# Two stores waited for one stage later, the first tile of three output projections split between ScalarE and VectorE, and the last mLSTM chunk finished by VectorE

## The chip, the cores and the metric

The kernel is one program on one core of a Trainium2 chip. The metric is the device time of that core in microseconds (us), taken as the median of repeated runs. A second kind of record is a profiled execution: every instruction of one execution with its start, its length and, where the profiler can infer it, the instruction that released it.

The engines are TensorE (PE; its weight loads are PEld), VectorE (DVE), ScalarE (ACT), GpSimd (POOL) and SyncE (SP). Here SP does nothing but issue transfers (DMAs). A "q" behind an engine's name means its instruction queue, which also carries branches, waits and DMA issues.

## The reference, cut to what matters

Everything is float32, with a sequence S of 1024 rows and a width D of 1024. Two blocks run one after the other.

```
def first_block(x, ...):
    z = rmsnorm(x, norm_pre_g) @ w_in            # q, k, v, gates, conv parts
    ...                                          # dilated window attention and a gated conv
    y = concat([attn_out, conv_out]) @ w_out
    return x + rmsnorm(y, norm_post_g)

def hybrid_mixer(xn, w_in, b_gate, ..., w_out):
    qk, v, o, i_pre, f_pre, u, sv, gates = split(xn @ w_in)
    qk  = silu(causal_depthwise_conv(qk, conv_w, conv_b))
    h   = mlstm_chunkwise(q, k, v, i_pre + b_i, f_pre + b_f)   # 8 chunks of 128 rows, 4 heads of 256
    y_a = rmsnorm(h, mh_norm_g) * sigmoid(o)
    y_b = gelu(u) * (tril(w_s) @ rmsnorm(gelu(sv)) + b_s)      # spatial gating
    g_a, g_b = split(sigmoid(gates + b_gate))
    return (g_a * y_a + g_b * y_b) @ w_out

def second_block(x, mem, ...):
    x = x + hybrid_mixer(rmsnorm(x), ...)
    x = x + memory_cross_attention(rmsnorm(x), rmsnorm(mem), ...)   # ends in out @ w_xo
    x = x + hierarchical_moe(rmsnorm(x), ...)
    return rmsnorm(x, norm_f_g)
```

## The kernel before

Every float32 matrix product is made of three products of rounded parts. An operand is cut into a high part (rounded by a copy into the fp32r type) and a low part (the operand minus its high part); `products` (L261 to L266) issues high by high, high by low and low by high. So each operand of a matmul has to be rounded and subtracted by some engine before TensorE can use it. Weights go through a `Weights` object: SP loads half a panel (`w_raw`), `round_hi` rounds a chunk of 128x512, `take_lo` subtracts it. `prepare` does both on POOL (L214 and L219, two instructions a chunk), and `before` lets ACT round the chunks of the next panel.

The program is a row of blocks. In a block each engine has its own list of instructions, with semaphores between them, and at a block's end all engines join: no engine starts the next block before the last one has come to the end of this one. The blocks that the change touches, in their order in the program:

- `project_out` with the tag o1, the output projection after the attention. It works in 8 tiles of 128 rows. ACT rounds a tile (L1069, after a wait for a small constant that DVE sets, L1081 and L1113), POOL subtracts (L1019, `split_cols`, semaphore `rest`), TensorE makes the 2 x 8 groups of three products of the tile (L264 to L266, `o_ps`) after its wait for `rest` at L1046, and the norm, the residual and the transpose of the rows follow. The same function runs again as o2 after the mLSTM and as o3 after the memory attention.
- `spatial_gate` (sgu): makes y_b times its gate and stores it in DRAM as 8 tiles, `yb_rows` (L1199). SP then waits until all 8 stores have landed (L1200) and only then comes to the block's end.
- `output_gate` (og): makes the gate that multiplies y_a and stores it as 8 tiles, `og_rows` (L1314), with the same wait by SP at L1315.
- `project_qkv`: projects q, k, v and the input and forget gates of the mLSTM. TensorE first works on the panels (`qkv_ps`) and then on the gates (`if_ps`), whose weights POOL splits (L1419 to L1436) at the head of its list.
- `mlstm`: 8 chunks. For each, DVE divides the numerators (L1773) and inverts the norms (L1784); ACT scales the rows by them (`scale_rows`, L1829, four instructions, one a head); POOL multiplies by the stored gate (L1641) and adds the stored y_b times gate (L1643, semaphore `m_ready`); TensorE transposes the sum (`turn_mixed`, L1690); ACT copies it into the columns of the output projection (`keep_mixed`, L1834). Between chunks POOL prepares the weights of o2 (L214, L219); the last of them stand behind its work on the last chunk. POOL also issues the loads of the gate and of y_b (L1646).

Between `mlstm` and o2, and between o1 and sgu, `retire_semaphores` (L111 to L116) adds a second meeting of the engines that clears semaphores. There is no scheduler: the order on each engine is the order in which its list is written, and an engine works its list strictly from the top.

Of the kernel before, what the change touches and what calls it, by code (L numbers as in the profile page):

```python
# [19 lines left out]
F32 = mybir.dt.float32  # L20
# [3 lines left out]
ALU = mybir.AluOpType  # L24
ACT = mybir.ActivationFunctionType
# [913 lines left out]
def project_out(c, tag, weights, plain, cols, src, dst, gain, hT_lo=None, post_gain=None, next_weights=None, keep=None,  # L939
# [7 lines left out]
    with ExitStack() as s:  # L947
# [15 lines left out]
        rms_ready, scaled, turned = c.sem(f"{tag}_rms"), c.sem(f"{tag}_scaled"), c.sem(f"{tag}_turned")  # L963
        h_hi, h_lo = c.sem(f"{tag}_h_hi"), c.sem(f"{tag}_h_lo")
        taken = h_hi if router else h_lo
        if keep is not None:
# [4 lines left out]
        def tile(buffer, t):  # L971
            return buffer[:, :, t * P:(t + 1) * P]

        with nc.Block() as block:
# [40 lines left out]
            @block.gpsimd  # L1015
            def _(pool):
                for t in range(NT):
                    pool.wait_ge(rounded, t + 1)
                    nc.gpsimd.tensor_tensor(tile(cols, t), tile(plain, t), m_hi[:, t % 2, :, :].bitcast(F32),  # L1019
                                            ALU.subtract).then_inc(rest, 1)  # L1020
                    if next_weights and t >= 1:
                        n = next_weights.pre
                        next_weights.prepare(pool, n * (t - 1) // (NT - 1), n * t // (NT - 1))

            @block.tensor
            def _(pe):
# [18 lines left out]
                for t in range(NT):  # L1045
                    pe.wait_ge(rest, t + 1)  # L1046
                    if t >= 2:
                        pe.wait_ge(y_ready, t - 1)
                    for n in range(2):
                        for k in range(KC):  # L1050
                            ins = products(pe, ps[:, t % 2, n * BANK:(n + 1) * BANK],
                                           (m_hi[:, t % 2, k, :], cols[:, k, t * P:(t + 1) * P]),
                                           (weights.hi(KC * n + k), weights.lo(KC * n + k)), k == 0, k == KC - 1)
                    ins.then_inc(done, 1)
                    if t >= 1:
                        turn(t - 1)
                    if router and t >= 2:
                        score(t - 2)
# [6 lines left out]
            def _(act):  # L1065
# [10 lines left out]
                def take_hi(t):  # L1076
                    act.wait_ge(turned, t + 1)
                    out = tile(plain if router else cols, t)
                    nc.scalar.activation(out, pt[:, :].rearrange("p (k n) -> p k n", k=KC), ACT.Copy).then_inc(h_hi, 1)

                act.wait_ge(eps_ready, 1)  # L1081
                round_hi(0)
                round_hi(1)
                for t in range(NT):
# [12 lines left out]
            def _(dve):  # L1097
# [5 lines left out]
                def scale(t):  # L1103
                    dve.wait_ge(rms_ready, t + 1)
                    c.vstep(dve, nc.vector.reciprocal(ss[:, 5, t:t + 1], ss[:, 4, t:t + 1]))
                    if t >= 1:
                        dve.wait_ge(turned, t)
                        if keep is not None:
                            dve.wait_ge(kept, 16 * t)
                    nc.vector.scalar_tensor_tensor(xs[:, :], x[:, t % 2, :], ss[:, 5, t:t + 1], g[:, :],  # L1110
                                                   ALU.mult, ALU.mult).then_inc(scaled, 1)

                nc.vector.memset(eps[:, :], EPS).then_inc(eps_ready, 1)  # L1113
                dve.wait_ge(g_in, 16 if post_gain is None else 32)
# [51 lines left out]

def spatial_gate(c, weights, hT, yb_dram):

# [6 lines left out]
    with ExitStack() as s:  # L1175
# [15 lines left out]
        gate_ready, mixed, mix_kept = c.sem("sgu_gate_ready"), c.sem("sgu_mixed"), c.sem("sgu_mix_kept")  # L1191
        y_out = c.sem("sgu_y_out")
        with nc.Block() as block:
            @block.sync
            def _(sp):
                weights.load(sp, *halves)
                for t in range(NT):
                    sp.wait_ge(gated, per + NT + t + 1)
                    sp.dma_start(yb_t[t], sv[:, t, :]).then_inc(y_out, 16)  # L1199
                sp.wait_ge(y_out, 16 * NT)  # L1200

# [88 lines left out]

def output_gate(c, weights, hT, og_dram):

# [5 lines left out]
    with ExitStack() as s:  # L1298
# [5 lines left out]
        done, freed = weights.done, weights.freed  # L1304
        bias_in, gate_ready, gated, out = c.sem("og_bias_in"), c.sem("og_gate_ready"), c.sem("og_gated"), c.sem("og_out")
        with nc.Block() as block:
            @block.sync
            def _(sp):
                sp.dma_start(gbias[:, :], io["b_gate_2"][0:D].partition_broadcast(P)).then_inc(bias_in, 16)
                sp.dma_start(gain[:, :], io["mh_norm_g_2"].partition_broadcast(P)).then_inc(bias_in, 16)  # L1310
                weights.load(sp, *halves)
                for t in range(NT):
                    sp.wait_ge(gated, NT + t + 1)
                    sp.dma_start(og_t[t], og[:, t, :]).then_inc(out, 16)  # L1314
                sp.wait_ge(out, 16 * NT)  # L1315

# [10 lines left out]
            def _(act):  # L1327
                gates = 0
                weights.before(act, span.start)
                for g in span:  # L1330
                    i, kind, a, wd, t = groups[g]
# [40 lines left out]

def project_qkv(c, weights, hT, qk_dram, v_dram, maxima, carry, cols, decay):

# [11 lines left out]
    with ExitStack() as s:  # L1386
# [25 lines left out]
        with nc.Block() as block:  # L1412
            @block.sync
            def _(sp):
                weights.load(sp, *halves)
# [47 lines left out]
            def _(act):  # L1463
# [21 lines left out]

                weights.before(act, g0)
                for g in span:
                    i, kind, a, wd, t = groups[g]
# [27 lines left out]
            @block.vector  # L1516
            def _(dve):
                nc.vector.memset(z[:, :, 0:3], 0.0).then_inc(pads, 1)
                dve.wait_ge(small_in, 16 * (TAPS + 1))
# [55 lines left out]
def mlstm(c, qk_dram, v_dram, maxima, carry, cols, decay, og_dram, yb_dram, mT, next_weights):  # L1575
# [5 lines left out]
    with ExitStack() as s:  # L1581
# [29 lines left out]
        with nc.Block() as block:  # L1611
# [20 lines left out]
            def _(pool):  # L1632
# [4 lines left out]
                for t in range(NT):  # L1637
                    m = hh[:, t % 2, :]
                    pool.wait_ge(rows_scaled, t + 1)
                    pool.wait_ge(og_in[t % 2], 16 * (t // 2 + 1))  # L1640
                    c.gstep(pool, nc.gpsimd.tensor_tensor(m, m, og[:, t % 2, :], ALU.mult))  # L1641
                    pool.wait_ge(yb_in, 16 * (t + 1))
                    nc.gpsimd.tensor_tensor(m, m, yb[:, :], ALU.add).then_inc(m_ready, 1)  # L1643
                    if t + 1 < NT:
                        pool.wait_ge(m_ready, t + 1)
                        pool.dma_start(yb[:, :], yb_t[t + 1]).then_inc(yb_in, 16)  # L1646
# [84 lines left out]
            def _(dve):  # L1731
# [48 lines left out]
                def invert_rms(t):  # L1780
# [3 lines left out]
                    nc.vector.reciprocal(ss[:, 2, :], ss[:, 1, :]).then_inc(rstd_ready, 1)  # L1784

                nc.vector.memset(eps[:, :], EPS)
                nc.vector.memset(v[:, :, :, MD:MV], 1.0)
# [5 lines left out]
                for t in range(NT):  # L1793
# [11 lines left out]
                    head(t, 3)  # L1805
                invert_rms(NT - 1)

            @block.scalar
            def _(act):
# [30 lines left out]
                for t in range(NT):  # L1840
# [15 lines left out]
                    if t >= 1:  # L1856
                        keep_mixed(t - 1)
                scale_rows(NT - 1)
                keep_mixed(NT - 1)
# [839 lines left out]
def build(nc, io):  # L2699
# [12 lines left out]
    with ExitStack() as ctx:  # L2712
# [8 lines left out]
        with ExitStack() as late:  # L2721
            with ExitStack() as front:
# [4 lines left out]
                with ExitStack() as left:  # L2727
# [13 lines left out]
                    hT = Halves(cols, hT_lo)  # L2741
                    spatial_gate(c, mixer, hT, yb)
                    output_gate(c, mixer, hT, og)
                    rows = front.enter_context(ExitStack())
# [3 lines left out]
                    decay = rows.enter_context(nc.sbuf_tensor("ml_decays", [P, MH, NT], F32, side="right"))  # L2748
                    project_qkv(c, mixer, hT, qk2, v2, maxima, carry, ml_cols, decay)
                with ExitStack() as left:  # L2750
# [46 lines left out]
```

## Time and profile before

| | |
|---|---|
| time, median of 3 runs | 2865.39 us (2865.11 to 2871.08) |
| profiled execution's own time | 2864.44 us |
| its span, first to last instruction | 2862.6 us |
| mean granted TensorE clock in it | 0.954 of full speed |
| TensorE busy | 2569.6 us, 90% |
| VectorE busy | 1301.8 us, 45% |
| ScalarE busy | 1184.2 us, 41% |
| GpSimd busy | 636.3 us, 22% |

Two lines of the page's timeline, which cuts the span into 40 slices of 71.6 us each and gives the share of each in tenths, are these: TensorE's busy share, and the clock that it was granted.

```
PE   7999968879899999999997879999985999999990
PEclk9999989999999999999998989999986999999995
```

A busy time counts only work, not waits. Where an engine's first instruction after a pause is listed, the bracket at the end of the row tells how long the engine had done nothing and what came last before it could go on. A "PEq L1306" there means TensorE's own queue, at the branch with which it enters the block that begins at that line.

### The profile page before, as it was taken

What the parts mean: (1) busy time and instruction counts of PE and PEld (TensorE: products, weight loads), DVE (VectorE), ACT (ScalarE), POOL (GpSimd) and SP (SyncE); (2) the same over time, 40 slices, a digit from 0 to 9 for tenths busy, and PEclk for the clock granted to TensorE, in tenths of its full rate; (3) what the DMA queues carried; (4) which work ended last, traced back from release to release, by engine and by line L of the source; (5) the groups of instructions that cost most, each with busy time, mean ns of one, the idle gap of its engine ahead of it and who ended that gap; (6) DMA issues with size and microseconds to landing.
All of it is one profiled execution on the core that took longest, in us unless ns stands there. A gap on an engine that the chain in (4) does not pass through costs nothing. (4 is left out here: it accounts for less than half of the span.)

```text
span 2862.6 us, 31024 instructions
## 1 busy us (share of the span) xinstructions
PE 2569.6 (90%) x12104; PEld 2087.6 (73%) x12104; DVE 1301.8 (45%) x1705; ACT 1184.2 (41%) x1709; POOL 636.3 (22%) x524
## 2 busy tenths in 40 slices
PE   7999968879899999999997879999985999999990
PEld 6888856658787878768886757775774888888870
DVE  5530127754213212221545633005226888888884
ACT  4212227764241212222323522234313777777771
POOL 2212203323121213231301552244100111111100
PEclk9999989999999999999998989999986999999995
DMA  5433145522210131132215522441344999999966
GB/s 180 148 128 97 30 112 137 136 77 98 91 59 30 52 110 59 66 98 81 91 50 184 162 96 81 133 155 59 103 167 170 376 379 383 381 379 378 370 243 244
DMA packets 168417, 455.76 MB, mean 159 GB/s; under 512 B 17776, under 2 KB 85392, under 8 KB 155600
## 3 DMA queue, kind: packets, MB, share of 16 engines
q1 hardware_dynamic: 119008, 386.82, 37.7%
q10 hardware_dynamic: 36480, 39.86, 4.0%
q0 software_dynamic: 12784, 27.11, 2.7%
q8 instruction: 97, 1.59, 0.2%
q14 instruction: 48, 0.39, 0.0%
HBM read 389.23 MB, written 82.31 MB: 165 GB/s over the span
## 5 line engine op out<-in xcount | busy, mean ns | idle before, releaser
L2579 DVE TENSOR_TENSOR ex_w_lo<-ex_w,ex_w_hi 128x2048 fp32r<-128x2048 f32 x198 | 448.0, 2290 | 83.9 <-ACT ex_w_hi L2523 82.0
L2523 ACT ACTIVATE ex_w_hi<-ex_w 128x2048 fp32r<-128x2048 f32 x198 | 378.8, 1914 | 53.1 <-PEq L2133 26.4
L219 POOL TENSOR_TENSOR p_w_lo<-w_raw,p_w_hi 128x512 fp32r<-128x512 f32 (+1 forms) x154 | 197.3, 1313 | 631.8 <-ACT p_w_hi L239 608.1
L219 POOL TENSOR_TENSOR p_w_lo_rest<-w_raw,p_w_hi_rest 128x512 fp32r<-128x512 f32 x94 | 122.9, 1342 | 274.9 <-ACT p_w_hi_rest L239 274.9
L264 PE MATMUL o_ps<-o_w_hi,o_m_hi 128*128 128x512 f32 x384 | 154.5, 402 | 19.8 <-POOL split_cols L1019 19.8
L266 PE MATMUL o_ps<-o_w_hi,split_cols 128*128 128x512 f32 x384 | 152.7, 398 | 0.0
L265 PE MATMUL o_ps<-o_w_lo,o_m_hi 128*128 128x512 f32 x384 | 152.6, 397 | 0.0
L264 PE MATMUL p_ps<-p_w_hi,hT_hi 128*128 128x512 f32 (+1 forms) x320 | 120.9, 378 | 0.0
L266 PE MATMUL p_ps<-p_w_hi,hT_lo 128*128 128x512 f32 (+1 forms) x320 | 118.4, 370 | 0.0
L265 PE MATMUL p_ps<-p_w_lo,hT_hi 128*128 128x512 f32 (+1 forms) x320 | 118.1, 369 | 0.0
L239 ACT ACTIVATE p_w_hi<-w_raw 128x512 fp32r<-128x512 f32 (+1 forms) x133 | 74.6, 600 | 103.4 <-DMA w_raw<-w_in 29.8
L2392 POOL DMA_INDIRECT ex_x<-xn_rows,slot_token x33 | 36.2, 1097 | 362.0 <-PE ex_px L2437 327.0
L264 PE MATMUL ex_pa<-ex_w_hi,ex_xT_hi 128*128 128x512 f32 x264 | 106.2, 402 | 5.7 <-DVE ex_xT_lo L2584 2.9
L264 PE MATMUL ex_py<-ex_w_hi,ex_hT_hi 128*128 128x512 f32 x264 | 107.5, 407 | 1.9 <-DVE ex_hT_lo L2588 1.9
L264 PE MATMUL ex_pb<-ex_w_hi,ex_xT_hi 128*128 128x512 f32 x264 | 106.9, 405 | 0.0
L266 PE MATMUL ex_pa<-ex_w_hi,ex_xT_lo 128*128 128x512 f32 x264 | 106.0, 402 | 0.0
L265 PE MATMUL ex_pa<-ex_w_lo,ex_xT_hi 128*128 128x512 f32 x264 | 105.9, 401 | 0.0
L265 PE MATMUL ex_py<-ex_w_lo,ex_hT_hi 128*128 128x512 f32 x264 | 105.1, 398 | 0.0
L266 PE MATMUL ex_py<-ex_w_hi,ex_hT_lo 128*128 128x512 f32 x264 | 105.1, 398 | 0.0
L266 PE MATMUL ex_pb<-ex_w_hi,ex_xT_lo 128*128 128x512 f32 x264 | 104.7, 397 | 0.0
L265 PE MATMUL ex_pb<-ex_w_lo,ex_xT_hi 128*128 128x512 f32 x264 | 104.2, 395 | 0.0
L1019 POOL TENSOR_TENSOR split_cols<-plain_cols,o_m_hi 128x1024 fp32r<-128x1024 f32 x24 | 57.3, 2392 | 209.5 <-ACT o_m_hi L1069 209.5
(430 smaller groups left out, 6471.7 us busy)
## 6 DMA issues: line engine op xcount, KB each, us to landing
ex_w<-w SPq DMA_DIRECT2D x99, 2048.0 KB, 13.3
w_raw<-w_in SPq DMA_DIRECT2D x42, 1024.0 KB, 5.2
att_k<-k_columns SPq DMA_DIRECT2D x48, 256.0 KB, 7.5
x_rows<-o_x SPq DMA_DIRECT2D x24, 512.0 KB, 2.6
w_raw<-w_out SPq DMA_DIRECT2D x8, 1024.0 KB, 9.7
qk_columns<-qk_y ACTq DMA_DIRECT2D x16, 512.0 KB, 2.6
ml_qk<-qk_columns SPq DMA_DIRECT2D x8, 1024.0 KB, 6.5
o_x<-x_rows SPq DMA_DIRECT2D x16, 512.0 KB, 3.8
```

Of the source, the lines that this page charges most:

```text
L219: emit(self.lo(n)[:, 0:w], self.half(n // (KC // 2), w)[:, n % (KC // 2), :], self.hi(n)[:, 0:w].bitcast(F32), ALU.subtract).then_inc(self ...
L239: copy = lambda out, in_: self.c.nc.scalar.activation(out, in_, ACT.Copy)
L264: pe.matmul(out, a, x, start=start, stop=False)
L265: pe.matmul(out, a, y, start=False, stop=False)
L266: return pe.matmul(out, b, x, start=False, stop=stop)
L1019: nc.gpsimd.tensor_tensor(tile(cols, t), tile(plain, t), m_hi[:, t % 2, :, :].bitcast(F32), ALU.subtract).then_inc(rest, 1)
L2392: nc.gpsimd.indirect_dma_start(xg[:, b % 2, :], None, xn, bass.IndirectOffsetOnAxis(slot_token[:, b:b + 1].bitcast(U32), 0), bounds_check= ...
L2523: nc.scalar.activation(w_hi[:, n % RING, :], raw_half(n), ACT.Copy).then_inc(hi_done, 1)
L2579: nc.vector.tensor_tensor(w_lo[:, n % RING, :], raw_half(n), w_hi[:, n % RING, :].bitcast(F32), ALU.subtract).then_inc(down_lo if m == "w2 ...
```

## The change

Four edits.

1. SP no longer waits in `spatial_gate` for its stores. The semaphore that counts them is made by the caller, and ACT waits for it in the next block, `output_gate`, behind the rounding of its first chunks.
2. The same for `output_gate`: ACT and DVE wait for its stores in `project_qkv`.
3. In `project_out` (three calls), tile 0 is rounded by ACT in two halves of four chunks each, and DVE, not POOL, subtracts each half. TensorE waits for the first half ahead of its first chunk and for the second ahead of its fifth. ACT no longer waits for DVE's constant ahead of the rounding. POOL subtracts tiles 1 to 7.
4. In `mlstm`, the last chunk's rows are scaled, gated and mixed by DVE (`mix_last`): four instructions that multiply a head by its norm and by the gate, and one that adds. ACT's four instructions and POOL's two of the last chunk are gone.

```
# project_out
             def _(pool):
                 for t in range(NT):
-                    pool.wait_ge(rounded, t + 1)
-                    nc.gpsimd.tensor_tensor(tile(cols, t), tile(plain, t), m_hi[:, t % 2, :, :].bitcast(F32),
-                                            ALU.subtract).then_inc(rest, 1)
+                    if t >= 1:
+                        pool.wait_ge(rounded, t)
+                        nc.gpsimd.tensor_tensor(tile(cols, t), tile(plain, t), m_hi[:, t % 2, :, :].bitcast(F32),
+                                                ALU.subtract).then_inc(rest, 1)
...
                 pe.wait_ge(weights.lo_done, 2 * KC)
                 for t in range(NT):
-                    pe.wait_ge(rest, t + 1)
+                    if t >= 1:
+                        pe.wait_ge(rest, t)
...
                         for k in range(KC):
+                            if t == 0 and n == 0 and k % (KC // 2) == 0:
+                                pe.wait_ge(first_lo, 1 + k // (KC // 2))
...
+                for half in range(2):
+                    nc.scalar.activation(first_part(m_hi[:, 0, :, :], half), first_part(plain, half), ACT.Copy
+                                         ).then_inc(first_hi, 1)
+                round_hi(1)
                 act.wait_ge(eps_ready, 1)
-                round_hi(0)
-                round_hi(1)
...
+                for half in range(2):
+                    dve.wait_ge(first_hi, half + 1)
+                    nc.vector.tensor_tensor(first_part(cols, half), first_part(plain, half),
+                                            first_part(m_hi[:, 0, :, :], half).bitcast(F32), ALU.subtract
+                                            ).then_inc(first_lo, 1)
                 nc.vector.memset(eps[:, :], EPS).then_inc(eps_ready, 1)
# spatial_gate, SP
-                sp.wait_ge(y_out, 16 * NT)
# output_gate, SP and ACT
-                sp.wait_ge(out, 16 * NT)
...
                 weights.before(act, span.start)
+                act.wait_ge(y_out, 16 * NT)
# project_qkv, ACT and DVE
                 weights.before(act, g0)
+                act.wait_ge(og_out, 16 * NT)
...
             def _(dve):
+                dve.wait_ge(og_out, 16 * NT)
                 nc.vector.memset(z[:, :, 0:3], 0.0).then_inc(pads, 1)
# mlstm, POOL: the loop's mult and add
-                    m = hh[:, t % 2, :]
-                    pool.wait_ge(rows_scaled, t + 1)
...
                     if t + 1 < NT:
+                        m = hh[:, t % 2, :]
+                        pool.wait_ge(rows_scaled, t + 1)
...
# mlstm, DVE, called behind invert_rms(NT - 1)
+                def mix_last():
+                    t = NT - 1
+                    dve.wait_ge(og_in[t % 2], 16 * (t // 2 + 1))
+                    dve.wait_ge(yb_in, 16 * NT)
+                    dve.wait_ge(rstd_ready, NT)
+                    for h in range(MH):
+                        m, at = hh[:, t % 2, h * MD:(h + 1) * MD], slice(h * MD, (h + 1) * MD)
+                        ins = nc.vector.scalar_tensor_tensor(m, m, ss[:, 2, h:h + 1], og[:, t % 2, at], ALU.mult, ALU.mult)
+                    c.vstep(dve, ins)
+                    nc.vector.tensor_tensor(hh[:, t % 2, :], hh[:, t % 2, :], yb[:, :], ALU.add).then_inc(m_ready, 1)
# mlstm, ACT
-                scale_rows(NT - 1)
                 keep_mixed(NT - 1)
```

What stands on VectorE from the end of the mLSTM into o2 (`ml_hh` are the chunk's rows, `ml_ss` the inverted norms, `ml_og` and `ml_yb` the loaded gate and y_b, `o_m_hi` the rounded tile) is this before:

```order
L1773 TENSOR_SCALAR ml_hh<-ml_p_n,ml_den 128x256
L1777 SCALAR_TENSOR_TENSOR ml_state<-ml_state,ml_decays,ml_p_c 128x514
L1784 RECIPROCAL ml_ss<-ml_ss 128x4
L1611 UNCONDITIONAL_BRANCH
L1096 UNCONDITIONAL_BRANCH
L1113 MEMSET o_eps 128x1
L1124 TENSOR_TENSOR o_x<-o_ps,o_x 128x1024
```

And this now:

```order
L1789 TENSOR_SCALAR ml_hh<-ml_p_n,ml_den 128x256
L1793 SCALAR_TENSOR_TENSOR ml_state<-ml_state,ml_decays,ml_p_c 128x514
L1800 RECIPROCAL ml_ss<-ml_ss 128x4
L1809 SCALAR_TENSOR_TENSOR ml_hh<-ml_hh,ml_ss,ml_og 128x256 x4
L1811 TENSOR_TENSOR ml_hh<-ml_hh,ml_yb 128x1024
L1627 UNCONDITIONAL_BRANCH
L1106 UNCONDITIONAL_BRANCH
L1125 TENSOR_TENSOR split_cols<-plain_cols,o_m_hi 128x4x128 x2
L1128 MEMSET o_eps 128x1
L1139 TENSOR_TENSOR o_x<-o_ps,o_x 128x1024
```

Five instructions stand ahead of the block's end (the first branch) and two ahead of the constant of the next block. On GpSimd, the same place before, from the load of the last y_b tile to the end of the mLSTM (`o_w_hi` and `o_w_lo` are the weights of o2):

```order
L1646 DMA ml_yb<-yb_rows 128x1024
L214 CAST o_w_hi<-w_raw 128x512
L219 TENSOR_TENSOR o_w_lo<-w_raw,o_w_hi 128x512
L214 CAST o_w_hi<-w_raw 128x512
L219 TENSOR_TENSOR o_w_lo<-w_raw,o_w_hi 128x512
L1641 TENSOR_TENSOR ml_hh<-ml_hh,ml_og 128x1024
L1643 TENSOR_TENSOR ml_hh<-ml_hh,ml_yb 128x1024
L214 CAST o_w_hi<-w_raw 128x512
L219 TENSOR_TENSOR o_w_lo<-w_raw,o_w_hi 128x512
L214 CAST o_w_hi<-w_raw 128x512
L219 TENSOR_TENSOR o_w_lo<-w_raw,o_w_hi 128x512
L1611 UNCONDITIONAL_BRANCH
```

And now:

```order
L1662 DMA ml_yb<-yb_rows 128x1024
L214 CAST o_w_hi<-w_raw 128x512
L219 TENSOR_TENSOR o_w_lo<-w_raw,o_w_hi 128x512
L214 CAST o_w_hi<-w_raw 128x512
L219 TENSOR_TENSOR o_w_lo<-w_raw,o_w_hi 128x512
L214 CAST o_w_hi<-w_raw 128x512
L219 TENSOR_TENSOR o_w_lo<-w_raw,o_w_hi 128x512
L214 CAST o_w_hi<-w_raw 128x512
L219 TENSOR_TENSOR o_w_lo<-w_raw,o_w_hi 128x512
L1627 UNCONDITIONAL_BRANCH
```

The two instructions on the last chunk are gone, and the four chunks of weights follow one another without a wait between them. SP's row of transfers is the same in both kernels; only its two waits, ahead of the branches that end `spatial_gate` and `output_gate`, are gone.

## Rows read from the trace of the kernel before

**Rows 1.** The page, engines over the whole span: busy us (share) xinstructions

```profile
PE 2569.6 (90%) x12104; PEld 2087.6 (73%) x12104; DVE 1301.8 (45%) x1705; ACT 1184.2 (41%) x1709; POOL 636.3 (22%) x524
```

**Rows 2.** Waits of TensorE: us in total, times, longest us

```profile
PE o_ps L264 <- POOL split_cols L1019: 19.8, 3, 8.2
```

**Rows 3.** Timeline, end of spatial_gate: start us, us, engine line op [idle before <-releaser]

```profile
1029.80 0.32 SPq L1199 DMA_DIRECT2D yb_rows<-sgu_v  x1
...
1033.73 0.77 PE L264 MATMUL og_ps<-p_w_hi,split_cols 128*128 128x512 f32 x1 [6.12 <-PEq L1193]
```

**Rows 4.** Timeline, end of output_gate and head of project_qkv

```profile
1217.38 0.32 SPq L1314 DMA_DIRECT2D og_rows<-og  x1
...
1220.59 0.77 PE L264 MATMUL qkv_ps<-p_w_hi_rest,split_cols 128*128 128x512 f32 x1 [7.92 <-PEq L1306]
...
1231.00 0.42 PE L264 MATMUL if_ps<-split_cols,w_if_hi 128*36 128x512 f32 x1 [2.20 <-POOL w_if_lo L1436]
```

**Rows 5.** Timeline, end of the attention and head of o1

```profile
633.21 1.26 POOL L761 TENSOR_TENSOR plain_cols<-att_tot,plain_cols 128x512 f32<-128x512 f32 x1
...
634.79 0.35 SPq L989 DMA_DIRECT2D o_x<-x  x1
...
634.96 2.00 ACT L1069 ACTIVATE o_m_hi<-plain_cols 128x1024 fp32r<-128x1024 f32 x2 [2.62 <-DVE o_eps L1113]
...
636.09 2.35 POOL L1019 TENSOR_TENSOR split_cols<-plain_cols,o_m_hi 128x1024 fp32r<-128x1024 f32 x1 [1.62 <-ACT o_m_hi L1069]
...
638.58 0.76 PE L264 MATMUL o_ps<-o_w_hi,o_m_hi 128*128 128x512 f32 x1 [6.90 <-POOL split_cols L1019]
```

**Rows 6.** Two lines elsewhere, by shape: ns min/median/max, first and last start us

```profile
L239 ACT ACTIVATE p_w_hi_rest<-w_raw x94: 612/632/637, 746.4 to 1930.0; 128x512 fp32r<-128x512 f32 x94
L1361 DVE TENSOR_TENSOR og<-og,og_gate x16: 691/693/1804, 1087.2 to 1215.9; 128x512 f32<-128x512 f32 x16
```

**Rows 7.** Timeline, the last chunk of the mLSTM and head of o2

```profile
1670.80 1.27 POOL L219 TENSOR_TENSOR o_w_lo<-w_raw,o_w_hi 128x512 fp32r<-128x512 f32 x1
...
1675.88 2.34 POOL L1643 TENSOR_TENSOR ml_hh<-ml_hh,ml_yb 128x1024 f32<-128x1024 f32 x1
...
1678.32 1.94 PE L1690 MATMUL ml_p_t<-const_small,ml_hh 128*128 128x128 f32 x8 [7.80 <-issue]
...
1680.29 1.02 ACT L1834 ACTIVATE plain_cols<-ml_p_t 128x1024 f32<-128x1024 f32 x1 [6.91 <-PE ml_p_t L1690]
1680.75 1.26 POOL L219 TENSOR_TENSOR o_w_lo<-w_raw,o_w_hi 128x512 fp32r<-128x512 f32 x1
1684.65 0.34 SPq L989 DMA_DIRECT2D o_x<-x_rows  x1
```

**Rows 8.** The last load of y_b: line, and its transfer's time

```profile
L1646 POOL DMA_DIRECT2D ml_yb<-yb_rows x1: 592/592/592, 1667.6 to 1667.6; - x1
...
DMA to landing us min/median/max: 4.1/4.1/4.1
```

**Rows 9.** Timeline, two equal VectorE instructions beside GpSimd's subtractions, near the start

```profile
79.71 2.75 POOL L219 TENSOR_TENSOR p_w_lo<-w_raw,p_w_hi 128x512 fp32r<-128x512 f32 x2
...
80.88 0.42 DVE L473 TENSOR_TENSOR rope_rot<-rope_rot,rope_b 128x256 f32<-128x256 f32 x1
...
81.22 1.51 DVE L474 TENSOR_TENSOR rope_rot<-rope_rot,rope_b 128x256 f32<-128x256 f32 x1
```

**Rows 10.** Timeline, end of o1 and head of spatial_gate

```profile
743.70 1.22 DVE L1100 TENSOR_TENSOR h2T_lo<-o_pt,split_cols 128x1024 fp32r<-128x1024 f32 x1 [3.12 <-ACT split_cols L1079]
746.26 0.38 SPq L200 DMA_DIRECT2D w_raw<-w_in  x1
```

**Rows 11.** Stretches after restarts: us, busy us (xcount) by engine, granted clock, DMA share, GB/s

```profile
638.58:642.14 3.56, 3.56 (x9) 2.78 (x10) 0.00 (x0) 0.00 (x0) 2.18 (x1) 0.50 1.02 320
...
1220.59:1225.84 5.25, 5.25 (x12) 4.11 (x13) 0.00 (x0) 0.00 (x0) 4.95 (x7) 0.50 0.85 276
...
1231.00:1235.00 4.00, 4.00 (x18) 1.98 (x19) 0.00 (x0) 0.00 (x0) 4.00 (x4) 1.00 0.73 71
```

More of the change, by code:

```diff
@@ L964, in project_out @@
         h_hi, h_lo = c.sem(f"{tag}_h_hi"), c.sem(f"{tag}_h_lo")
+        first_hi, first_lo = c.sem(f"{tag}_first_hi"), c.sem(f"{tag}_first_lo")
         taken = h_hi if router else h_lo
@@ L972, in tile, with first_part @@
             return buffer[:, :, t * P:(t + 1) * P]
+        def first_part(buffer, half):
+            return buffer[:, KC // 2 * half:KC // 2 * (half + 1), 0:P]
         with nc.Block() as block:
@@ L1164, with spatial_gate @@
 SGU_PANELS, GATE_PANELS, QKV_PANELS = (0, 6), (6, 10), (10, 16)
-def spatial_gate(c, weights, hT, yb_dram):
+def spatial_gate(c, weights, hT, yb_dram, y_out):
     nc, io = c.nc, c.io
@@ L1191, in spatial_gate @@
         gate_ready, mixed, mix_kept = c.sem("sgu_gate_ready"), c.sem("sgu_mixed"), c.sem("sgu_mix_kept")
-        y_out = c.sem("sgu_y_out")
         with nc.Block() as block:
@@ L1288, in _, with output_gate @@
                         nc.vector.tensor_tensor(y, y, gb[:, (g - 1) % NB, :], ALU.mult).then_inc(gated, 1)
-def output_gate(c, weights, hT, og_dram):
+def output_gate(c, weights, hT, og_dram, y_out, out):
     nc, io = c.nc, c.io
@@ L1304, in output_gate @@
         done, freed = weights.done, weights.freed
-        bias_in, gate_ready, gated, out = c.sem("og_bias_in"), c.sem("og_gate_ready"), c.sem("og_gated"), c.sem("og_out")
+        bias_in, gate_ready, gated = c.sem("og_bias_in"), c.sem("og_gate_ready"), c.sem("og_gated")
         with nc.Block() as block:
@@ L1370, with project_qkv @@
 C_A, C_FLOOR, C_WS = range(3)
-def project_qkv(c, weights, hT, qk_dram, v_dram, maxima, carry, cols, decay):
+def project_qkv(c, weights, hT, qk_dram, v_dram, maxima, carry, cols, decay, og_out):
     nc, io = c.nc, c.io
@@ L1637, in _ @@
                 for t in range(NT):
-                    m = hh[:, t % 2, :]
-                    pool.wait_ge(rows_scaled, t + 1)
[L1640 to L1643, printed above, removed]
-                    if t + 1 < NT:
+                    if t + 1 < NT:
+                        m = hh[:, t % 2, :]
+                        pool.wait_ge(rows_scaled, t + 1)
+                        pool.wait_ge(og_in[t % 2], 16 * (t // 2 + 1))
+                        c.gstep(pool, nc.gpsimd.tensor_tensor(m, m, og[:, t % 2, :], ALU.mult))
+                        pool.wait_ge(yb_in, 16 * (t + 1))
+                        nc.gpsimd.tensor_tensor(m, m, yb[:, :], ALU.add).then_inc(m_ready, 1)
                         pool.wait_ge(m_ready, t + 1)
@@ L1806, in _ @@
                 invert_rms(NT - 1)
+                mix_last()
             @block.scalar
@@ L2741, in build @@
                     hT = Halves(cols, hT_lo)
-                    spatial_gate(c, mixer, hT, yb)
-                    output_gate(c, mixer, hT, og)
+                    yb_out, og_out = c.sem("sgu_y_out"), c.sem("og_out")
+                    spatial_gate(c, mixer, hT, yb, yb_out)
+                    output_gate(c, mixer, hT, og, yb_out, og_out)
                     rows = front.enter_context(ExitStack())
@@ L2748, in build @@
                     decay = rows.enter_context(nc.sbuf_tensor("ml_decays", [P, MH, NT], F32, side="right"))
-                    project_qkv(c, mixer, hT, qk2, v2, maxima, carry, ml_cols, decay)
+                    project_qkv(c, mixer, hT, qk2, v2, maxima, carry, ml_cols, decay, og_out)
                 with ExitStack() as left:
```

## The prediction

> **What bounds the kernel now.** I read the page's engine totals first: TensorE is busy nine tenths of the span, the others under half [rows 1]. So an edit on another engine counts only where TensorE stands still because of it. Then the list of what TensorE waited for: the three output projections' first matmuls waited 19.8 us in all for GpSimd's subtraction [rows 2]. Then the timeline at each block's end that the change touches; the reader is to see in each row the bracket, which is TensorE's idle time, and what ended last before it. TensorE stands still 6.12 us between spatial_gate and output_gate [rows 3], 7.92 us between output_gate and project_qkv [rows 4], 6.90 us ahead of o1 [rows 5] and 7.80 us ahead of the last transposes of the mLSTM [rows 7]. All are gaps in one chain of blocks, and the work behind each can only move with its start, so what is cut from a gap should come off the total, except for what the clock takes.
>
> The clock comes last. After such a gap the matmuls start at a granted clock of 0.50, the level of 1.2 GHz, and stay there for 3.56 us after o1's restart and 5.25 us after project_qkv's, the shortest and the longest of five such stretches. After a gap of 2.20 us, ahead of the gate projection, the clock stayed at 1.00, which is 2.4 GHz [rows 4, 11].
>
> **Edit 1, the y_b stores.** SP's last store issue ends at 1029.80 + 0.32 = 1030.12, TensorE's next matmul starts at 1033.73, and SP's wait for landed stores lies between [rows 3]. Without it the block's end costs what it costs where no store is waited for: at the end of the attention GpSimd ended at 633.21 + 1.26 = 634.47 and SP's next issue came at 634.79, 0.32 later [rows 5]. I add 0.15 for TensorE's first weight load, an estimate: restart at 1030.6, so -3.1 us. The wait is now ACT's. It stands behind rounding for the next panel, and ACT's own work there begins only with TensorE's first finished group of 24 matmuls; nine or so take 3.56 us at the low clock [rows 11], so the group ends past 1036, when the stores (which let SP go before 1033.73) have long landed. No stall.
>
> **Edit 2, the gate's stores.** Likewise 1217.38 + 0.32 = 1217.70, and with 0.47 a restart at 1218.2 in place of 1220.59: -2.4 us [rows 4]. GpSimd's split of the gate weights starts with the block and ends just ahead of 1231.00, where TensorE had waited 2.20 us for it. So from restart to that point it is GpSimd's 10.4 us that count, not TensorE's: the chain shifts whole, and a longer or shorter stretch at low clock changes nothing while it stays under those 2.20 us. The new waits stand on ACT, behind rounding, and on DVE, ahead of a memset and of work on the gate projection that comes after 1231; both are over by then.
>
> **Edit 3, tile 0 in halves, three times.** Now ACT starts at 634.96 behind DVE's constant, rounds a tile in half of 2.00 us, GpSimd subtracts for 2.35 us, and TensorE starts at 638.58 [rows 5]. New: ACT starts at about 634.85. Half a tile is 128x512; ACT's copy of that shape takes 0.63 us and a two-input VectorE instruction of it 0.69 us [rows 6]. The handoffs are those of before, 0.13 us from ACT to GpSimd and 0.14 us from GpSimd to TensorE [rows 5]. That gives 634.85 + 0.63 + 0.13 + 0.69 + 0.14 = 636.44, so -2.1 us a call. The 1.804 us maximum of the VectorE line [rows 6] is the bound if GpSimd works beside it: then -1.0 us. I take the median, since GpSimd has nothing to do there until ACT has rounded tile 1. The second half is ready some 0.7 us after the first, and TensorE needs it after 12 matmuls of over 0.2 us. Tile 1 is rounded some 0.2 us later than now and subtracted in 2.35 us, far inside the 48 matmuls of tile 0. The three calls do the same: 3 x -2.1 = -6.4 us with the rounding. Their gaps were 6.90, 8.2 and, by what is left of 19.8, 4.7 us [rows 2].
>
> **Edit 4, the last chunk.** Now GpSimd's add ends at 1675.88 + 2.34 = 1678.22. TensorE and ACT take 1680.29 + 1.02 - 1678.22 = 3.09 us from there, but GpSimd, with two chunks of weights still behind the add, ends at 1680.75 + 1.26 = 1682.01, and SP's first issue of o2 is at 1684.65 [rows 7]. VectorE can start when y_b has landed, 1667.60 + 4.1 = 1671.7 [rows 8]. Its cost is not shown before, so it is bounded. *Free of GpSimd*: four two-input instructions on 128x256 at 0.42 us [rows 9] and one on 128x1024 at 1.22 us [rows 10], 2.9 us: the sum is ready at 1674.6, and GpSimd's weights are done before that matters. *In turns with GpSimd*: GpSimd, without the mixing, goes through its weights in one go from 1670.80, next to it. A VectorE instruction that took 0.42 us alone took 1.51 us when it fell beside a subtraction by GpSimd, ending 81.22 + 1.51 = 82.73, which is 0.27 us after GpSimd's 79.71 + 2.75 = 82.46 [rows 9]. So it waited for it and then ran. GpSimd's first subtraction ends at 1672.07 and the two chunks behind it take 1682.01 - 1678.22 = 3.79 us [rows 7]; in full turns the sum is ready at 1672.07 + 3.79 + 4 x 0.27 + 1.22 = 1678.2, no earlier than now, and with 0.42 each at 1678.8.
>
> The Trainium skill has this as a rule (SBUF — State Buffer, section "Who interferes with whom"): a VectorE instruction with two inputs in SBUF contends with a GpSimd instruction that reads SBUF, and the later of the two waits for the earlier one whole. By it all five new instructions wait in turn and the mix gains nothing in itself, as with the 1.51 us; by the free price it would be ready 3.6 us sooner. It speaks against this edit, and the trace agrees with it.
>
> I take the turns, 1678.2, as the row is that of the same two kinds of instruction. A gain comes all the same from the end of the block: GpSimd's last weights no longer stand behind the mix. They end by 1678.8, and ACT's copy ends the block at 1678.2 + 3.1 = 1681.3. From a DVE end at 743.70 + 1.22 = 744.92 to SP's issue at 746.26 the same kind of block end, with the second meeting, took 1.34 us [rows 10]. SP then issues at 1682.6: -2.1 us. The bounds are -5.6 (free: 1674.6 + 3.1 + 1.3 = 1679.0) and -1.5 (0.42 each).
>
> **Sum.** -3.1 - 2.4 - 6.4 - 2.1 = -14.0 us. The profiled execution took 2864.44 us by its own time (span 2862.6 and 1.8 around it), 0.95 under the median of 2865.39, so I subtract from the median: 2851.4 us. The price of the low clock I leave as it is: half of a stretch, 1.8 to 2.6 us at each of the four places where it counts, and the gaps all stay longer than 2.20 us.
>
> **Rivals.**
> *A: the low clock ends when it did before.* If it were tied to what went before and not to the restart, the matmuls that start earlier would run at half rate until then, and edits 1, 3 and 4 would give half. For it: 0.50 after every gap. Against it: the stretches differ in length by 1.7 us with no relation to the gap. -(3.1 + 6.4 + 2.1)/2 - 2.4 = -8.2: 2857.2 us.
> *B: the change doesn't do what it says at the two stores.* Something else in the block's end, or ACT's or DVE's new wait, lasts as long as the stores. For it: the idle brackets name only TensorE's queue, not the store. Against: nothing else works between 1030.12 and 1033.5. Edits 3 and 4 are left, -8.5: 2856.9 us.
> *C: the mix is free of GpSimd*, and edit 4 gives 5.6: 2847.9 us. Against it are the rows above; for it, that a GpSimd rounding, half of what it does there, has one input, and no row shows that beside VectorE.
> *D, slower: the stretches at low clock grow.* At o1, og, o2 and o3 each 1 us of it costs 0.5 us. It decides once the four together have grown by 28 us, twice the sum; 10 us each would give 2865.4 - 14.0 + 20 = 2871.4 us. Against it: the longest seen is 5.25 us, and shorter gaps leave no reason for longer ones.
>
> **How the numbers follow.** Forecast 0.64, A 0.13, B 0.06, C 0.13, D 0.04. The forecast's own range is 2848 to 2855: 0.5 us up or down for each of edits 1 and 2, 1 for edit 4, and 1 to 2 us for stretches of other length, among them o3's, whose gap falls to 2.6 us, between 2.20 and 4.7, and which may lose its stretch whole (-2.2). To hold 8 in 10 it goes from C's side, 2845.5, to past A and B, 2858. What can be told from no change is 0.2%, 5.7 us: of A, B and the forecast some 0.09 fall inside it, D is slower with 0.04, and 0.87 is left for faster.
>
> **What the profile after would show.** TensorE's idle time at og's first matmul about 3.0 in place of 6.12 and at project_qkv's 5.5 in place of 7.92, with the gap of about 2.2 at the gate projection still there; ahead of o1 4.8, released by DVE; the transposes of the last chunk no earlier than now against the chunk's start, VectorE's four short instructions stretched to 0.8 us or more with GpSimd's between them, and SP's first issue of o2 about 4.4 us behind VectorE's add. Rows of the stores' landing on ACT or DVE as the releaser of a long wait would prove B; 0.42 us for each short instruction, C; stretches at 0.50 of 6 us and more, D. Stretches longer by just the time that the restart moved would be A.

## The result: 21 us less, and the profile after

The changed kernel took 2844.54 us (median of 5 runs, 2840.23 to 2849.58) against 2865.11 us, a ratio of 0.9923 with a 95% interval of 0.9912 to 0.9934. The time lies below the predicted range, which ended at 2845.5. A second set of runs gave 2846.88 us against 2865.19, ratio 0.9932 (0.9918 to 0.9946); the median of all 11 runs is 2846.87.

The page of the profiled execution after (2844.54 us by its own time), its span and the engines' busy time, and TensorE's waits: us in total, times, longest.

```profile
span 2842.2 us, 31028 instructions
PE 2566.8 (90%) x12104; PEld 2084.0 (73%) x12104; DVE 1312.9 (46%) x1716; ACT 1184.7 (42%) x1708; POOL 625.8 (22%) x519
```

```profile
PE o_ps L264 <- DVE split_cols L1125: 10.9, 3, 4.6
...
PE qkv_ps L264 <- PEq L1320: 5.7, 1, 5.7
...
PE og_ps L264 <- PEq L1207: 3.1, 1, 3.1
...
PE if_ps L264 <- POOL w_if_lo L1450: 3.0, 1, 3.0
```

TensorE is as busy as before [rows 1]; 2.8 us of its busy time are gone. The three projections wait 10.9 us in place of 19.8 [rows 2], now for VectorE. The gaps at og and project_qkv are 3.1 and 5.7 us in place of 6.12 and 7.92 [rows 3, 4]. The gap ahead of the gate projection is still there and has grown from 2.20 us [rows 4] to 2.99. The timeline after, at those places and at the head of o1:

```profile
636.07 1.15 ACT L1090 ACTIVATE o_m_hi<-plain_cols 128x512 fp32r<-128x512 f32 x2 [2.46 <-PEq L723]
...
636.73 1.29 DVE L1125 TENSOR_TENSOR split_cols<-plain_cols,o_m_hi 128x512 fp32r<-128x512 f32 x2 [2.40 <-ACT o_m_hi L1090]
...
637.57 0.77 PE L264 MATMUL o_ps<-o_w_hi,o_m_hi 128*128 128x512 f32 x1 [4.62 <-DVE split_cols L1125]
...
1030.59 0.33 SPq L1323 DMA_DIRECT2D og_bias<-b_gate  x1
1030.78 0.74 PE L264 MATMUL og_ps<-p_w_hi,split_cols 128*128 128x512 f32 x1 [3.06 <-PEq L1207]
...
1214.92 0.76 PE L264 MATMUL qkv_ps<-p_w_hi_rest,split_cols 128*128 128x512 f32 x1 [5.66 <-PEq L1320]
...
1225.35 0.64 PE L264 MATMUL if_ps<-split_cols,w_if_hi 128*36 128x512 f32 x1 [2.99 <-POOL w_if_lo L1450]
```

SP issues og's first load 0.40 us after its last store issue (the second of two that begin at 1029.27 and take 0.92). At o1, ACT starts 0.33 us behind the end of the attention and TensorE 1.50 us behind ACT; before, it was 3.62 us [rows 5]. The end of the mLSTM after:

```profile
1666.19 0.61 POOL L214 CAST o_w_hi<-w_raw 128x512 fp32r<-128x512 f32 x1
...
1667.39 3.92 DVE L1809 SCALAR_TENSOR_TENSOR ml_hh<-ml_hh,ml_ss,ml_og 128x256 f32<-128x256 f32 x4 [0.24 <-DMA ml_yb<-yb_rows]
1668.09 0.80 POOL L214 CAST o_w_hi<-w_raw 128x512 fp32r<-128x512 f32 x1
1668.97 1.32 POOL L219 TENSOR_TENSOR o_w_lo<-w_raw,o_w_hi 128x512 fp32r<-128x512 f32 x1
1670.24 0.80 POOL L214 CAST o_w_hi<-w_raw 128x512 fp32r<-128x512 f32 x1
1671.12 1.32 POOL L219 TENSOR_TENSOR o_w_lo<-w_raw,o_w_hi 128x512 fp32r<-128x512 f32 x1
1671.35 2.17 DVE L1811 TENSOR_TENSOR ml_hh<-ml_hh,ml_yb 128x1024 f32<-128x1024 f32 x1
1673.62 1.94 PE L1706 MATMUL ml_p_t<-const_small,ml_hh 128*128 128x128 f32 x8 [7.04 <-issue]
1675.60 1.02 ACT L1862 ACTIVATE plain_cols<-ml_p_t 128x1024 f32<-128x1024 f32 x1 [7.75 <-PE ml_p_t L1706]
1677.89 0.34 SPq L993 DMA_DIRECT2D o_x<-x_rows  x1
```

VectorE's mix and GpSimd's weights go in turns, the four short instructions in 3.92 us and the add in 2.17. GpSimd is slower too: a rounding takes 0.80 us against 0.61 before the mix. The block ends 1.27 us behind ACT's copy, and no longer behind GpSimd.

One more row moved that no edit names. Behind the last scatter of expert rows, GpSimd runs through a loop of register and branch instructions (15 passes over experts that are not there), then drains its queue, and only then the last block can start. Of that loop, here are the register instruction and the drain, before and then after: ns min/median/max, first and last start us.

```profile
L2368 POOLq ALU_OP  x15: 32/32/53, 2798.3 to 2807.3; - x15
...
L2373 POOLq DRAIN  x1: 5457/5457/5457, 2807.5 to 2807.5; - x1
```

```profile
L2395 POOLq ALU_OP  x15: 32/32/53, 2780.4 to 2786.7; - x15
...
L2400 POOLq DRAIN  x1: 5457/5457/5457, 2786.8 to 2786.8; - x1
```

Each instruction takes what it took, but 14 passes take 6.3 us and not 9.0. The difference lies in the pauses between the instructions: a pass takes 0.62 us before and 0.44 now. From the scatter to SP's first issue of the last block it was 15.81 us before and is 12.97 us now:

```profile
2797.43 0.97 POOL L2398 DMA_INDIRECT y_rows<-ex_y,slot_row  x1 [8.77 <-ACT ex_y L2543]
...
2813.24 0.35 SPq L2637 DMA_DIRECT2D cb_gain<-norm_f_g  x1
```

```profile
2779.51 0.98 POOL L2425 DMA_INDIRECT y_rows<-ex_y,slot_row  x1 [7.24 <-ACT ex_y L2570]
...
2792.48 0.35 SPq L2664 DMA_DIRECT2D cb_gain<-norm_f_g  x1
```

### The profile page after: what moved, and what is told of

Its sections match the earlier page's. It is cut to its first block and busy times, and to the rows that moved or that the text cites. A ratio compares the mean times of both kernels' runs of the same rounds, so it can differ in the third digit from the quotient of the medians.

```text
span 2842.2 us, 31028 instructions
## 1 busy us (share of the span) xinstructions
PE 2566.8 (90%) x12104; PEld 2084.0 (73%) x12104; DVE 1312.9 (46%) x1716; ACT 1184.7 (42%) x1708; POOL 625.8 (22%) x519
## 5 line engine op out<-in xcount | busy, mean ns | idle before, releaser
L264 PE MATMUL o_ps<-o_w_hi,o_m_hi 128*128 128x512 f32 x384 | 154.1, 401 | 10.9 <-DVE split_cols L1125 10.9
L787 PE MATMUL att_ps_s<-att_k,att_q 128*128 128x512 f32 (+3 forms) x288 | 74.0, 369 | 32.6 <-DMA att_k<-k_columns 19.8
```

The lines of the kernel that those rows point to most:

```text
L264: pe.matmul(out, a, x, start=start, stop=False)
L787: ins = pe.matmul(ps_s[:, i % 2, u:u + m], qs[:, h % 2, a * P:(a + 1) * P], ks[:, h % 2, part, u:u + m], start=(part == 0), stop=(part == 1))
```

## The experiments

**Each part alone.** e1 to e3 are the kernel before with edits 1 and 2, with edit 3, and with edit 4; the diffs are the pieces shown above.

> The kernel before with edits 1 and 2 alone (the two waits for stores moved). Theory 1 (each edit gives the gap that it closes, the rest of the 21 us is TensorE's low clock and the last blocks, which differ from run to run): TensorE's idle time at og's first matmul 3.1 us, at project_qkv's 5.7 us, 5 us less in time, 2860 us, and runs of one kernel lie on a line of time against granted clock. Theory 2 (an edit is worth more than its gap, since later stages fall better with it): 8 us or more below before, at the same granted clock.

> The kernel before with edit 3 alone (tile 0 of the three output projections in halves). Theory 1: idle time ahead of o1 4.6 us, o2 about 5.9, o3 2.4, 6.8 us less in time, 2858 us. Theory 2: 9 us or more.

> The kernel before with edit 4 alone (VectorE finishes the last mLSTM chunk). Theory 1: the transposes start 0.7 us sooner after the last inverted norms, the first issue of o2 comes 2.7 us sooner, 2.8 us less in time, 2862 us; VectorE's four short instructions take about 1 us each between GpSimd's. Theory 2: 4 us or more.

| kernel | time, us | below before | ratio (95%) |
|---|---|---|---|
| e1, stores | 2860.00 | 5.25 | 0.9977 (0.9967 to 0.9987) |
| e2, halves | 2854.01 | 11.24 | 0.9957 (0.9941 to 0.9973) |
| e3, mix | 2860.99 | 4.26 | 0.9984 (0.9975 to 0.9993) |
| before, 23 runs beside them | 2865.25 | | |

Put in us, the intervals are 3.7 to 9.5 below before for e1, 7.7 to 16.9 for e2 and 2.0 to 7.2 for e3, so the times alone can't tell the theories apart; the traces have to. e1's median gave its gaps and nothing more: idle 3.10 at og and 5.63 at project_qkv, read from its slowest execution (2865.30 us). e2 closed what was expected, with 4.62, 5.93 and 2.42 us of idle time ahead of o1, o2 and o3, 6.8 us in all, but gave 4.4 us more than that. e3 missed a part of what was expected: its transposes started 0.2 us later after the last inverted norms, not 0.7 sooner, since y_b landed 1.06 us behind the norms there and 0.16 in the changed kernel; SP's first issue of o2 came 1.9 us sooner, not 2.7. Its four short instructions took 0.82 to 1.48 us, as expected. So theory 1 as it was written fell for e2, and theory 2 did not explain why e1 gave nothing extra. The time behind the last scatter tells the two apart: it is 15.80 us in e1, as before, and 13.03 and 12.80 us in e2 and e3. Both of these take instructions out of GpSimd's program; e1 takes none. These are the kernels side by side, the new theory's table (counts and times from each trace):

| kernel | GpSimd instructions executed ahead of the loop | loop with its load, us | last scatter to SP's first issue, us |
|---|---|---|---|
| before | 689 | 10.34 | 15.81 |
| e1 | 689 | 10.33 | 15.80 |
| e2 | 686 | 7.25 | 13.03 |
| e3 | 685 | 7.33 | 12.80 |
| after | 682 | 7.50 | 12.97 |
| e6 | 689 | 10.33 | 15.80 |
| e7 | 693 | 10.06 | 15.53 |

**The loop.** e5 is the changed kernel again. e6 is the changed kernel, and e7 the kernel before, with memsets on GpSimd at the head of o1, 7 in e6 and 4 in e7:

```
             def _(pool):
+                if tag == "o1":
+                    for n in range(7):
+                        nc.gpsimd.memset(pad[:, n:n + 1], 0.0)
                 for t in range(NT):
```

> The changed kernel once more, with its own runs of the kernel before on the same chip. Theory 1 (gaps 14.8 us, and 2.9 us because GpSimd's loop of register instructions behind the last scatter takes 7.5 us and not 10.3): 2847.5 us, 17.7 below before. Theory 2 (something more is gained that no gap shows): 20 us or more below.

> The changed kernel with 7 memsets of one column added to GpSimd at the head of o1, where it has nothing to do, so that GpSimd's program has as many instructions in front of that loop as before (689 executed, in place of 682). If the loop's time hangs on where its code lies: loop back to 10.3 us, first issue of the last block 15.8 us behind the last scatter in place of 13.0, and 2.9 us more time than the changed kernel. If it hangs on what the edits do: 7.5 us, no change.

> The kernel before with 4 such memsets added at the same place and nothing else. If the code's place decides and the pattern repeats every 8 instructions (4 fewer was as fast as 3 and 7 fewer): the loop takes 7.3 us and the kernel with more work is 2.9 us faster, 2862.4. If the code's place decides without that pattern, or not at all: 10.3 us and no change.

e5 took 2846.88 us, 18.3 below before: theory 1 with the loop (17.7). e6 took 2849.86 (2847.88 to 2853.45), 3.0 more than e5 on the same chip, and the loop was back at its old pace:

```profile
L2399 POOLq ALU_OP  x15: 32/32/53, 2781.5 to 2790.5; - x15
...
L2404 POOLq DRAIN  x1: 5457/5457/5457, 2790.7 to 2790.7; - x1
```

All edits are in e6, and o1 is some 2150 us ahead of the loop. So it isn't what the edits do that makes the loop fast, but how many instructions stand ahead of it in GpSimd's program. e7 was a miss: 4 more instructions gave 10.06 us and no change (2866.46, ratio 1.0003, 0.9994 to 1.0012), so the pattern of 8 instructions that was guessed isn't there. Which places are fast stays open.

The traces hold one more difference. Into every slow loop (before, e1, e6, e7) falls an 8 KB transfer on the queue q14, one of the two that carry instructions, 2.5 us behind the start of the last scatter; into none of the eight fast ones does it. These are the two instruction queues from that scatter to the drain, first before, then after (transfers, MB, share):

```profile
q8 instruction: 1, 0.02, 0.9%
q14 instruction: 1, 0.01, 0.2%
```

```profile
q8 instruction: 1, 0.02, 1.2%
```

That fits a loop that lies otherwise in the fetched code. It isn't shown as the cause: it is one transfer, and the passes after it are as slow as the others.

**The mix without GpSimd.** e8 moves GpSimd's last two chunks of weights out of the last chunk of the mLSTM.

```
# mlstm, POOL
-                    upto = next_weights.pre * (t + 1) // NT
+                    upto = next_weights.pre * min(t + 1, NT - 1) // NT
# project_out, POOL behind the subtraction; PE's first wait, and a wait ahead of the last two groups of tile 0
+                    if t == 1 and tag == "o2":
+                        weights.prepare(pool, 2 * KC - 2, 2 * KC)
-                pe.wait_ge(weights.lo_done, 2 * KC)
+                pe.wait_ge(weights.lo_done, 2 * KC - 2 if tag == "o2" else 2 * KC)
+                            if tag == "o2" and t == 0 and KC * n + k >= 2 * KC - 2:
+                                pe.wait_ge(weights.lo_done, KC * n + k + 1)
```

> The changed kernel with GpSimd's last two chunks of o2's weights moved out of the mLSTM's last chunk: GpSimd prepares them in o2 behind its first subtraction, and TensorE waits for them only at tile 0's last two groups. VectorE's mix then has no GpSimd beside it but the end of one subtraction. If GpSimd's turns are what holds the mix (four short instructions in 3.9 us and the add in 2.2): short ones 0.4 us each, the add 1.2 us, mix over 2.6 us sooner, first issue of o2 2.7 us sooner against the chunk's inverted norms, and 2 to 3 us less time. If the length of VectorE's instructions has another cause: mix as before, no gain or 1 us lost.

The timeline of e8 at the mix:

```profile
1663.89 1.26 POOL L219 TENSOR_TENSOR o_w_lo<-w_raw,o_w_hi 128x512 fp32r<-128x512 f32 x1
1664.31 2.31 DVE L1813 SCALAR_TENSOR_TENSOR ml_hh<-ml_hh,ml_ss,ml_og 128x256 f32<-128x256 f32 x4 [1.17 <-DMA ml_yb<-yb_rows]
1666.66 1.22 DVE L1815 TENSOR_TENSOR ml_hh<-ml_hh,ml_yb 128x1024 f32<-128x1024 f32 x1
1667.98 1.94 PE L1710 MATMUL ml_p_t<-const_small,ml_hh 128*128 128x128 f32 x8 [5.38 <-issue]
```

The mix takes 3.57 us in place of 6.13, the add 1.22 in place of 2.17, the last three short instructions 0.47 each, and the first of the four still waits for the subtraction that ends at 1665.15. So the turns with GpSimd are shown to be what held it. SP's first issue of o2 comes 1.6 us sooner against the inverted norms, not 2.7, since y_b landed 0.9 us later there; in e10, the same kernel, where y_b landed as in the changed kernel, it comes 2.7 us sooner. e8 took 2842.44 us and, run again as e10, 2844.37; 2842.56 over ten runs, 4.3 under the eleven of the changed kernel. That is more than the 2 to 3 us expected; the mix accounts for 2.7, and what gave the rest isn't shown.

> The kernel of e8 once more, to stand beside e9 on the same chip: 2842.4 us if the median of e8 holds from call to call, within the 1 to 3 us by which runs of one kernel differ with the granted clock.

**The clock.** e4 fills TensorE's gaps with matmuls whose result is thrown away; in o1 to o3, for example, ahead of the wait for the first half:

```
                 pe.wait_ge(weights.lo_done, 2 * KC)
+                for n in range(6):
+                    pe.matmul(ps[:, 1, 0:BANK], weights.hi(0)[:, 0:P], weights.hi(0)[:, 0:BANK], start=True, stop=True)
```

> The changed kernel, with matmuls whose result is thrown away in TensorE's gaps: 6 at the head of each output projection, 9 at the end of spatial_gate, 10 ahead of the gate projection in project_qkv, 5 ahead of the last transposes of the mLSTM. If the low clock after the gaps costs what its rows show (half of 4.1, 3.5, 3.5, 3.5 and 3.6 us): the granted clock is 1.00 after those five restarts and the time falls by 7 to 9 us to 2836. If the low clock were not tied to the gaps: no change or, by the added matmuls that come late, 1 to 3 us more.

First the changed kernel's stretches after its five restarts, then the same places in e4 (us, busy us (xcount) by engine, granted clock, DMA share, GB/s):

```profile
637.57:641.70 4.13, 4.13 (x10) 3.26 (x11) 0.47 (x2) 0.60 (x1) 2.36 (x1) 0.50 1.01 337
1030.78:1034.30 3.52, 3.52 (x9) 2.77 (x10) 0.00 (x0) 0.00 (x0) 0.00 (x0) 0.52 1.00 319
1225.35:1228.80 3.45, 3.45 (x9) 1.48 (x10) 0.00 (x0) 0.00 (x0) 3.45 (x3) 0.51 0.92 31
1679.43:1682.90 3.47, 3.47 (x9) 2.75 (x10) 0.46 (x2) 0.59 (x1) 2.36 (x1) 0.52 1.01 285
2007.41:2011.00 3.59, 3.59 (x10) 2.86 (x11) 0.47 (x2) 0.60 (x1) 2.38 (x1) 0.58 1.08 290
```

```profile
634.80:638.50 3.70, 3.15 (x8) 2.50 (x9) 1.30 (x3) 2.10 (x3) 1.20 (x2) 0.50 0.58 194
1030.22:1033.70 3.48, 3.48 (x15) 2.88 (x16) 0.00 (x0) 0.00 (x0) 0.00 (x0) 1.00 0.98 327
1225.00:1228.50 3.50, 3.50 (x17) 1.66 (x15) 0.00 (x0) 0.00 (x0) 3.15 (x3) 1.00 0.50 70
1675.50:1679.00 3.50, 3.50 (x11) 2.77 (x9) 1.26 (x3) 1.40 (x2) 2.02 (x1) 0.55 0.94 262
2004.00:2008.00 4.00, 3.85 (x17) 3.07 (x18) 1.30 (x3) 2.10 (x3) 1.69 (x1) 1.00 0.68 248
...
1327.10:1330.50 3.40, 3.40 (x9) 2.62 (x9) 0.00 (x0) 0.00 (x0) 0.00 (x0) 0.50 0.25 96
```

The fill held 2.4 GHz at og, at the gate projection and at o3, where 15 to 17 matmuls went where 9 or 10 had. At o1 and o2 it began only after gaps of 3.14 and 2.38 us, ran at 1.2 GHz itself, and at o1 came too late: the first matmul of the projection starts at 638.05, 2.72 us behind ACT's start at 635.33, in place of 1.50. In that execution a new stretch stood at 1327, in the middle of project_qkv, behind 24 transposes and 8 matmuls of 4 rows each, and no gap:

```profile
1323.20 1.64 PE L1476 MATMUL ml_pc<-const_small,ml_rows 4*128 4x4 f32 x24
1324.70 1.03 PE L1479 MATMUL ml_pd<-ml_decay,const_small 4*128 4x8 f32 x8
```

The time was 2844.40 us (2842.68 to 2847.92): of the 7 to 9 us expected, none to 2.5 were seen. e9 keeps e8's order and the fill only where it held:

```
-                for n in range(6):
+                for n in range(6 if tag == "o3" else 0):
                     pe.matmul(ps[:, 1, 0:BANK], weights.hi(0)[:, 0:P], weights.hi(0)[:, 0:BANK], start=True, stop=True)
```

> The kernel of e8 with thrown-away matmuls only where e4 kept the clock up without coming late: 9 at the end of spatial_gate, 10 ahead of the gate projection, 6 at the head of o3, and 3 ahead of the mLSTM's last transposes. If the stretches at low clock cost what their rows show (3.5, 3.5 and 3.6 us at half rate, and the transposes 1.9 us in place of 1.1): 5 to 6 us less than e8 in the same call, 2837. If the total of low clock only moves to other places, as the stretch at 1327 us in e4 may mean: within 2 us of e8.

e9 took 2840.08 us (2837.87 to 2843.97), 4.3 under e8's order beside it (e10) and 2.5 under the ten runs of that order, a ratio to before of 0.9911 (0.9897 to 0.9924). Its median is the lowest of all kernels here, but its runs overlap with e10's (2839.51 to 2844.88). The gain lies between the two expectations, and the traces of e9 and e10 tell why. og's stretch is gone (1.00 after the restart), and from og's first matmul to project_qkv's it takes 182.52 us in place of 184.09. At o3 1.8 us are saved, from the first matmul of the memory attention (`xa_pt`) to the router's (`rt_pk`), and the mLSTM's last transposes take 1.09 us in place of 1.94. The fill at the gate projection saved nothing. These are project_qkv's first matmul and the mLSTM's, in e10 and then in e9:

```profile
1214.42 0.77 PE L264 MATMUL qkv_ps<-p_w_hi_rest,split_cols 128*128 128x512 f32 x1 [5.63 <-PEq L1324]
...
1513.98 0.58 PE L1678 MATMUL ml_p_a<-ml_maxima,const_small 4*128 4x128 f32 x1 [12.07 <-DVE ml_state L1819]
```

```profile
1212.19 0.76 PE L264 MATMUL qkv_ps<-p_w_hi_rest,split_cols 128*128 128x512 f32 x1 [5.63 <-PEq L1329]
...
1511.75 0.58 PE L1685 MATMUL ml_p_a<-ml_maxima,const_small 4*128 4x128 f32 x1 [12.07 <-DVE ml_state L1828]
```

Both take 299.56 us. In e9's trace the stretch at 1327 us was there again, and it took back what the fill had won; in e4 (299.59 us) as well. So in this block the low clock moved, and at og and o3 it did not come back. What brings the stretch at 1327 isn't settled; e1, without any fill, had one there too.

## Why the prediction was wrong

Its steps on the gaps held. *Edit 1*: 3.1 us forecast, 6.12 to 3.06. *Edit 2*: 2.4 forecast, 2.26 measured; GpSimd's chain took 10.4 us from the restart to the gate projection, as forecast, and shifted whole. *Edit 3*: 6.4 forecast, 6.8 measured, with the half subtraction at 0.69 us and the restart 1.50 us behind ACT's start. *Edit 4*: 2.1 forecast in turns with GpSimd, 2.8 measured: from the end of the inverted norms the sum took 6.37 us against 7.13, so the mix itself gained 0.8 where nothing was forecast, and the rest came from the block's end as written. The 0.15 us that edits 1 and 2 add for TensorE's first weight load is read from no row; in the trace after, TensorE's first matmul of og starts 0.19 us behind SP's first issue.

Rival C, the free mix, fell: its short instructions would have taken 0.42 us, and they took 0.83 to 1.48. The rule of the Trainium skill that was weighed there (SBUF — State Buffer, "Who interferes with whom") agrees with e8: without GpSimd's reads the same add takes 1.22 us in place of 2.17. Rivals A and D needed longer stretches, by the 2 to 3 us that a restart moved or to 6 us and more; they took 3.5 to 4.1 us. Rival B fell with the gaps.

The step that failed is the sum: "-3.1 - 2.4 - 6.4 - 2.1 = -14.0 us". It counted each instruction that the edits take from GpSimd's program or add, but it put at nothing the pace of the code behind them. GpSimd's loop at the end is on the path, as SP's issue waits for it, and the way from the last scatter to that issue was shorter by 2.84 us, a fifth of the sum, for a reason that lies in none of the edits. e6 shows it by putting it back: 3.0 us. With it the measured terms are 3.1 + 2.3 + 6.8 + 2.8 + 2.8 = 17.8 us, against 18.3 in e5.

That the two come so close is in part luck, as the sum still leaves out the clock. Here a second step failed, in edit 2: "a longer or shorter stretch at low clock changes nothing while it stays under those 2.20 us". The stretch behind project_qkv's restart became shorter (3.62 us at 0.50, in place of 5.25 [rows 11]), so TensorE came to the gate projection sooner after it, the gap there grew to 2.99 us, and the clock behind it was 0.51 (the third of the five stretches above), where it had stayed at 1.00 [rows 11]. These are the mLSTM's first matmuls, before and then after:

```profile
1518.57 0.79 PE L1658 MATMUL ml_p_a<-ml_maxima,const_small 4*128 4x128 f32 x2 [12.07 <-DVE ml_state L1788]
```

```profile
1514.52 0.79 PE L1674 MATMUL ml_p_a<-ml_maxima,const_small 4*128 4x128 f32 x2 [12.07 <-DVE ml_state L1815]
```

From project_qkv's first matmul that is 297.98 us before and 299.60 after, 1.6 us lost. e2 and e7, with gaps of 2.18 and 2.10 us, kept the clock and took 298.0; e5, e6, e8 and e10, with 2.82 to 2.94, and e3, with 2.74, lost it and took 299.6 to 299.7; e1, with 2.44, lost it too and took 302.6 with a second stretch at 1329. About as much came back elsewhere: from o2's first matmul to o3's it took 331.93 us before and 327.98 after, 1.7 us less than the gap at o3 (4.68 to 2.42) explains.

The remaining 2 us of the first set are put down to the low clock, which the prediction left as it was "at each of the four places". This is not a constant: runs of one kernel lie on a line against the granted clock. Of the 23 runs of before beside e1 to e4, those at 0.956 took 2861.6 to 2862.2 us, those at 0.954 2863.7 to 2865.7, those at 0.952 2869.6 to 2873.5, which is 2.3 us for 0.001. The changed kernel's first five runs went from 2849.58 at 0.956 to 2840.23 at 0.960. The range's lower end, 2845.5, lies within that spread of the changed kernel, 9 us wide, and the range allowed for no term of that kind beyond 1 to 2 us. By the median of all 11 runs, 2846.87, the time would lie inside the range, but that would have been luck: 18.3 us were gained where the sum had 14.0.

The additions of e1 to e3, 20.75 us, fit too: the loop's 2.8 us is in e2 and again in e3, but only once in the changed kernel, which leaves 17.9.

## What to carry to other kernels

Idle time ahead of the bound engine could be forecast here from rows, to 0.2 us a gap, where a semaphore was moved behind the next stage's start or a first tile cut in half. What the clock does behind a changed gap is not in such a sum: it cost 1.6 us at the gate projection. An edit that changes how many instructions an engine runs can also move a later loop of that engine: compare the traces at loops far from the edit before a difference is put down to the edit, and pad the program to tell. Where two engines take turns, look for work of the one with slack that can go into the next stage: here that took the mix from 6.13 to 3.57 us.

## What the runs showed of the hardware

A loop of register and branch instructions on GpSimd took 7.25 to 7.50 us or 10.06 to 10.34 us, with the same instructions at 29 to 50 ns each in all but its first pass, by how many instructions stood ahead of it (682, 685, 686 against 689, 693). A rounding by GpSimd, with one input, took 0.80 us in place of 0.61 beside VectorE's two-input instructions. At the gate projection TensorE stayed at 2.4 GHz behind gaps of 2.10 to 2.20 us (before, e2, e7) and fell to 1.2 GHz at or soon after the end of gaps of 2.44 to 2.99 us (after, e1, e3, e5, e6, e8, e10). And its clock can fall without a gap: in e4 behind 32 small matmuls that kept TensorE busy from 1323.2 to 1325.7.
